# A chunk mask moved from TensorE to VectorE, and new begin, first quad and end in an encoder block with experts

### Which function is being tuned?

```python
def diff_attn_block(q1, q2, k1, k2, v, t0, lam):
    mask = (s // CHUNK)[None, :] <= (t // CHUNK)[:, None]
    def probs(q, k):
        sc = jnp.einsum('bhqd,bhkd->bhqk', q, k).astype(jnp.float32) / math.sqrt(d)
        return jax.nn.softmax(jnp.where(mask, sc, -jnp.inf), axis=-1)
    attn = probs(q1, k1) - lam * probs(q2, k2)
    return jnp.einsum('bhqk,bhkd->bhqd', attn.astype(v.dtype), v)

def reference(...):
    h = rmsnorm(x, mix_norm_g[l])
    proj = h @ w_in[l]
    ...
    merged = (jax.nn.sigmoid(g_sb) * (o_sb @ w_branch_sb[l])
              + jax.nn.sigmoid(g_da) * (o_da @ w_branch_diff[l]))
    x = x + merged @ w_out[l]
    h2 = rmsnorm(x, ffn_norm_g[l])
    # per expert: (silu(x @ w_gate) * (x @ w_up)) @ w_down
    x = x + hierarchical_moe(h2, w_group_router[l], w_expert_router[l], w_gate[l], w_up[l], w_down[l])
    return rmsnorm(x, final_norm_g)
```

### Which lines change?

- Attention: the four matmuls per head that added the chunk mask to the scores go; VectorE adds it in PSUM with two operations.
- Begin: eight more matmuls on the identity before the first pieces.
- End of the dense part: VectorE adds the first row half of the last column block when its own matmuls are done.
- First quad: ScalarE copies the first four column groups of x to contiguous tiles for the gather; the gathers stand in smaller parts between the matmuls of the first gate chunks; VectorE, not ScalarE, takes columns 4 to 7.
- End: the two halves of each of the last four chunks have their own semaphores, and the first half of the next block is multiplied before the combination of this one. The final sum of squares is one reduction, ScalarE starts its last squares one add earlier, and the first row half is scaled and stored in two parts.

```diff
--- before.py
+++ after.py
@@ -244,6 +244,7 @@
     selG = temp(TB * P).rearrange("p (m n) -> p m n", m=TB)
     selWT = temp(T)
     hidden, hT4 = (temp(512) for _ in range(2))
+    x_first = [v.rearrange("q (m c p) -> q m c p", m=TB, c=2) for v in (hT4, hidden)]
     outJ = at(B_X + TEMPS - 2048, 2048).rearrange("p (m d) -> p m d", m=TB)
 
 
@@ -306,6 +307,8 @@
     s_e, s_hS = sem("silu_ready"), sem("hidden_ready")
     s_ht, s_hT = sem("hidden_turned"), sem("hiddenT_ready")
     s_yn = sem("y_bank_done")
+    s_last0, s_xc = sem("last_piece_first_rows_done"), sem("first_chunks_copied")
+    s_half = [sem(f"last_chunk{n}_half_landed") for n in range(4)]
     s_yd, s_ya = sem("y_by_dve"), sem("y_by_act")
     s_comb, s_add = sem("combined"), sem("added")
     s_fss, s_xg = sem("final_squares"), sem("times_final_gain")
@@ -479,7 +482,7 @@
                     for c in range(2):
                         src = w_down_q[bass.ds(q, 1), :, :, 2 + c, e * 512:(e + 1) * 512].rearrange(
                             "q p e n -> p (q e) n")
-                        sp.dma_start(slot[:, :, c, :], src).then_inc(landed[s], 16)
+                        sp.dma_start(slot[:, :, c, :], src).then_inc(s_half[e] if c == 0 else landed[s], 16)
 
         load_quad(0)
         sp.wait_ge(s_steps, 3)
@@ -487,12 +490,12 @@
         with sp.Fori(1, last) as it:
             load_quad(it)
         load_quad(last, final=True)
-        for m in range(TB):
+        for n, (m, c0, width) in enumerate(((0, 0, 512), (0, 512, 512), (1, 0, 1024))):
             for k in range(2):
-                sp.wait_ge(s_out[k], m + 1)
-                cols = slice(k * 1024, (k + 1) * 1024)
+                sp.wait_ge(s_out[k], n + 1)
+                cols = slice(k * 1024 + c0, k * 1024 + c0 + width)
                 sp.dma_start(out_rows[:, m, cols], outS[:, m, cols]).then_inc(s_store, 16)
-        sp.wait_ge(s_store, 16 * 2 * TB)
+        sp.wait_ge(s_store, 16 * 6)
 
     @block.gpsimd
     def _(pool):
@@ -562,7 +565,7 @@
                                       src[:, m, c * P:(c + 1) * P], ident)
             mm.then_inc(s_turned, 1)
 
-        def piece(i, c, kc, banks, start, stop):
+        def piece(i, c, kc, banks, start, stop, first_half=None):
 
             pe.wait_ge(s_wl, i * PT + (c + 1))
             b = c % AHEAD
@@ -571,6 +574,8 @@
                 pe.matmul(o, xH[:, kc, cols], wH[b], start=start, stop=False)
                 pe.matmul(o, xL[:, kc, cols], wH[b], start=False, stop=False)
                 mm = pe.matmul(o, xH[:, kc, cols], wL[b], start=False, stop=stop)
+                if m == 0 and first_half is not None:
+                    mm.then_inc(first_half, 1)
             mm.then_inc(s_pu, 1)
 
 
@@ -593,6 +598,8 @@
             turn_rows(x0, j, 4 + j % 4)
 
         turn_x(0)
+        for _ in range(8):
+            pe.matmul(ps[:, 7, 0:P], ident, ident, start=True, stop=True)
         pe.wait_ge(s_gtT, 1)
 
         for c in range(PT):
@@ -665,13 +672,8 @@
             for mp, r in enumerate(halves):
                 pe.matmul(ps[:, 5 + mp, 0:128], qkT_da[r, 0, 0:P], qkT_da[r, 1, 0:P], start=True, stop=True)
             for mp, r in enumerate(halves):
-                pe.matmul(ps[:, 5 + mp, 128:384], qkT_da[r, 0, P:T], qkT_da[r, 1, :], start=False, stop=True,
+                mm = pe.matmul(ps[:, 5 + mp, 128:384], qkT_da[r, 0, P:T], qkT_da[r, 1, :], start=False, stop=True,
                           skip_group_check=True)
-            for mp in range(2):
-                pe.matmul(ps[:, 5 + mp, 0:128], ident16[:], mask16[:, 1, :], start=False, stop=True,
-                          skip_group_check=True)
-                mm = pe.matmul(ps[:, 5 + mp, 256:384], ident16[:], mask16[:, 1, :], start=False, stop=True,
-                               skip_group_check=True)
             mm.then_inc(s_sc, 1)
             for p in range(4, 9):
                 gate_piece(p)
@@ -808,7 +810,8 @@
                     piece(12, c, c // 2, (bank, bank + 2), c < 2, c >= PT - 2)
                 else:
                     bank = 4 + c // KC
-                    piece(13, c, c % KC, (bank, bank + 2), c % KC == 0, c % KC == KC - 1)
+                    piece(13, c, c % KC, (bank, bank + 2), c % KC == 0, c % KC == KC - 1,
+                          s_last0 if c == PT - 1 else None)
 
         for m in range(TB):
             pe.wait_ge(s_x2, 7 + m)
@@ -848,13 +851,18 @@
         def step(it, final=False):
 
 
-            def gather(b, ks=range(4)):
+            def gather(b, ks=range(4), signal=True, ahead=False):
                 for k in ks:
                     bank = 3 if b == 0 and k < 2 else 4 + b
+                    if not ahead and b == 1 and k >= 2:
+                        bank = 6
                     for m in range(TB):
-                        mm = pe.matmul(ps[:, bank, k * P:(k + 1) * P], x_chunks[:, m, 4 * b + k, :], selG[:, m, :],
+                        rows = x_chunks[:, m, 4 * b + k, :]
+                        if not ahead and b == 0:
+                            rows = x_first[k // 2][:, m, k % 2, :]
+                        mm = pe.matmul(ps[:, bank, k * P:(k + 1) * P], rows, selG[:, m, :],
                                        start=(m == 0), stop=(m == 1), skip_group_check=True)
-                if ks.stop != 2 or b == 0:
+                if signal:
                     mm.then_inc(s_gath, 1)
 
             def combine(k):
@@ -871,31 +879,48 @@
                 pe.wait_ge(s_sel, 1)
                 pe.wait_ge(s_yd, 1)
                 pe.wait_ge(s_ya, 1)
+                pe.wait_ge(s_xc, 1)
                 gather(0, range(0, 2))
-                keep_busy(8)
+                pe.wait_ge(s_xc, 2)
+                gather(0, range(2, 3), signal=False)
+                keep_busy(4)
 
             for i in range(4):
 
                 half, up = i // 2, i % 2
-                if i == 0:
-                    pe.wait_ge(s_xd, 3 * it + 1)
+                if isinstance(it, int):
+                    if i == 0:
+                        pe.wait_ge(s_xd, 1)
+                    elif i == 2:
+                        pe.wait_ge(s_xd, 5)
+                elif i == 0:
+                    pe.wait_ge(s_xd, 3 * it + 3)
                 elif i == 2:
-                    pe.wait_ge(s_xd, 3 * it + 3)
+                    pe.wait_ge(s_xd, 3 * it + 5)
                 if isinstance(it, int) and i == 0:
                     mlanded(pe, it, 0)
                 else:
                     for e in range(QUAD):
                         mlanded(pe, it, 4 * i + e)
                 for c in range(8):
-                    if isinstance(it, int) and i == 0 and c == 2:
-                        gather(0, range(2, 4))
-                        gather(1, range(0, 2))
-                    if i == 0 and c == 2:
-                        pe.wait_ge(s_xd, 3 * it + 2)
-                    if isinstance(it, int) and i == 0 and c == 4:
-                        gather(1, range(2, 4))
-                    if c == 4 and up == 0:
-                        pe.wait_ge(s_xa, 2 * it + (half + 1))
+                    if isinstance(it, int) and i == 0:
+                        if c == 2:
+                            gather(0, range(3, 4))
+                            gather(1, range(0, 1), signal=False)
+                            pe.wait_ge(s_xd, 2)
+                        if c == 4:
+                            gather(1, range(1, 2))
+                            gather(1, range(2, 3), signal=False)
+                            pe.wait_ge(s_xd, 3)
+                        if c == 6:
+                            gather(1, range(3, 4))
+                            pe.wait_ge(s_xd, 4)
+                    if not isinstance(it, int) and i == 0 and c == 2:
+                        pe.wait_ge(s_xd, 3 * it + 4)
+                    if c == 4 and i == 0 and not isinstance(it, int):
+                        pe.wait_ge(s_xa, 2 * it)
+                    if c == 4 and i == 2:
+                        pe.wait_ge(s_xa, 2 * it + 1)
                     if isinstance(it, int) and i == 0 and c in (2, 4, 6):
                         mlanded(pe, it, c // 2)
                     kc = 8 * half + c
@@ -927,15 +952,15 @@
                 pe.wait_ge(s_yd, 2 * it + 1)
                 pe.wait_ge(s_ya, 2 * it + 1)
                 pe.wait_ge(s_add, 8 * it + 4)
-                gather(0, range(0, 2))
-                gather(0, range(2, 4))
+                gather(0, range(0, 2), ahead=True)
+                gather(0, range(2, 4), ahead=True)
                 for b in range(1, 4):
-                    gather(b)
+                    gather(b, ahead=True)
             pe.wait_ge(s_hT, it + 1)
             pe.wait_ge(s_sw, it + 1)
             if not final:
-                pe.wait_ge(s_xd, 3 * it + 6)
-                pe.wait_ge(s_xa, 2 * it + 4)
+                pe.wait_ge(s_xd, 3 * it + 8)
+                pe.wait_ge(s_xa, 2 * it + 3)
 
             def down(c, n):
 
@@ -967,10 +992,14 @@
```

(51 more changed lines are left out.)

### Where does the old version spend its time?

How to read it: one execution, slowest core, us unless ns; L and a number is a source line. 1 busy time by engine, 2 the same in 40 slices (tenths; PEclk the granted TensorE clock), 3 DMA queues, 4 the chain that set the end, 5 groups by cost and what they waited for, 6 DMA issues and landing times.

```text
span 1620.6 us, 18545 instructions
## 1 busy us (share of the span) xinstructions
PE 1282.8 (79%) x7038; PEld 818.5 (51%) x7038; DVE 540.0 (33%) x1024; ACT 416.6 (26%) x800; POOL 37.2 (2%) x62
## 2 busy tenths in 40 slices
PE   8999999999999999999747647647648648558445
PEld 7888888887887888856214214114114115124111
DVE  5655558766767666421200200200200201101003
ACT  4544445656566555411000000000000000000001
POOL 2000001010000000000000000000000000000001
PEclk9999999999999999999978878869778879879778
DMA  9655545444434656799999999999999999999996
GB/s 334 226 193 207 190 173 208 156 156 147 149 138 150 246 188 233 295 374 431 431 430 432 429 432 432 430 432 432 430 432 432 429 433 432 430 433 431 430 428 247
DMA packets 77340, 529.14 MB, mean 327 GB/s; under 512 B 4624, under 2 KB 5344, under 8 KB 53616
## 3 DMA queue, kind: packets, MB, share of 16 engines
q1 hardware_dynamic: 76528, 524.88, 79.2%
q0 software_dynamic: 768, 3.65, 0.6%
HBM read 526.42 MB, written 2.10 MB: 326 GB/s over the span
## 4 chain that ended last, share of the span: by engine, by line
PE 58%; DMA 37%; DVE 2%; SPq 1%; issue 1%; ACT 1%; DVEq 0%; ACTq 0%
DMA arena<-in_w_up 21%; PE ps L571 13%; PE ps L573 12%; DMA arena<-in_w_down 12%; PE ps L572 12%; PE ps L903 9%; PE ps L943 5%; DMA arena<-in_w_gate 3%; SPq L476 1%; PE ps L855 1%; PE ps L867 1%; PE ps L561 0%; PE ps L834 0%; DVE split L1015 0%; PE ps L777 0%
## 5 line engine op out<-in xcount | busy, mean ns | idle before, releaser
L903 PE MATMUL ps<-arena,late 128*32 128x512 f32 x1776 | 276.6, 705 | 154.1 <-DMA arena<-in_w_up 152.8
L1015 DVE TENSOR_TENSOR split<-arena,split 128x512 fp32r<-128x512 f32 x448 | 307.1, 694 | 227.3 <-ACT split L1522 225.0
L571 PE MATMUL ps<-split 128*128 128x512 f32 x896 | 359.4, 401 | 4.8 <-DVE split L1015 2.7
L573 PE MATMUL ps<-split 128*128 128x512 f32 x896 | 351.2, 392 | 0.0
L572 PE MATMUL ps<-split 128*128 128x512 f32 x896 | 350.8, 392 | 0.0
L1522 ACT CAST split<-arena 128x512 fp32r<-128x512 f32 x448 | 274.7, 622 | 269.1 <-PE ps L573 268.2
L903 PE MATMUL ps<-late 128*32 128x512 f32 x264 | 133.0, 677 | 93.0 <-DMA arena<-in_w_gate 93.0
L903 PEld LDWEIGHTS ps<-arena,late 128*32 128x32 f32 x1776 | 70.5, 127 | 262.8 <-issue 173.7
L571 PEld LDWEIGHTS ps<-split 128*128 128x128 f32 x896 | 169.3, 189 | 39.4 <-issue 4.1
L573 PEld LDWEIGHTS ps<-split 128*128 128x128 f32 x896 | 169.2, 189 | 36.8
L572 PEld LDWEIGHTS ps<-split 128*128 128x128 f32 x896 | 169.5, 189 | 32.6
(11 more groups left out here) (259 smaller groups left out, 644.0 us busy)
## 6 DMA issues: line engine op xcount, KB each, us to landing
arena<-in_w_up SPq DMA_DIRECT2D x61, 2048.0 KB, 20.0
arena<-in_w_down SPq DMA_DIRECT2D x52, 2048.0 KB, 23.3
arena<-in_w_gate SPq DMA_DIRECT2D x48, 2048.0 KB, 21.3
arena<-in_w_in SPq DMA_DIRECT2D x39, 2048.0 KB, 7.5
late<-in_w_gate SPq DMA_DIRECT2D x15, 2048.0 KB, 13.0
arena<-in_w_out SPq DMA_DIRECT2D x8, 2048.0 KB, 7.7
late<-in_w_down SPq DMA_DIRECT2D x8, 2048.0 KB, 15.1
arena<-in_w_branch_sb SPq DMA_DIRECT2D x4, 2048.0 KB, 7.8
```

The lines of the kernel that those rows point to most:

```text
L571: pe.matmul(o, xH[:, kc, cols], wH[b], start=start, stop=False)
L573: mm = pe.matmul(o, xH[:, kc, cols], wL[b], start=False, stop=stop)
L903: mm = pe.matmul(ps[SLOTS * e:SLOTS * e + SLOTS, up, :], xgT[:, kc, SLOTS * e:SLOTS * e + SLOTS], expert_words(it, i, e, c), start=(kc == ...
L1015: dve.tensor_tensor(wL[b], piece_of_ring(c), wH[b].bitcast(F32), ALU.subtract).then_inc(s_wl, 1)
```

### How long did it take before?

| | us |
|---|---|
| time, median of 3 (lowest, highest) | 1621.22 (1619.38, 1622.51) |
| the profiled execution's own time; its span | 1622.48; 1620.6 |

### What was predicted before the run?

TensorE was taken to bound the dense stages, expert weights from about 720 to 1599.5 us, then TensorE alone. Attention 0, dense end -0.7, first quad -2.5 and kernel end -2.7 sum to -5.9 us: 1615.3 us, range 1611.5 to 1619.0.

### What happened to the run time?

New time over old: 0.9977, so close to no change.

The changed kernel takes 1616.84 us (median of 11 runs, 1616.28 to 1618.79) against 1621.95 us (median of 11, 1618.50 to 1622.57). The ratio is 0.9977, with a 95% interval of 0.9969 to 0.9986: faster by 0.23%. The ratio is worth 3.7 us (2.3 to 5.0); the two medians lie 5.1 us apart. The runs of the kernel before fall into two groups, 1618 to 1620 and 1621 to 1623 us, and its median depends on how many runs are of which: 27 and 19 later runs of the same kernel had medians of 1619.38 and 1619.44 us. The profiled executions span 1615.0 us and 1620.6 us, and that of the kernel before (1622.48) is of the upper group; so 5.6 us between the two traces is more than the ratio says.

The account below looks back on a forecast made before the run.

Parts of the forecast that it names:

- net 0: Attention heads: 2 to 3 us from removed mask matmuls, eaten by TensorE stalls of 0.2 to 0.3 us per head; ±2 us.
- a fuller stream of weights: First expert group, around 705 to 720 us: shorter gathers free slots 2 to 5 us earlier, filling 2.5 us of stream gaps.
- the new order of the matmuls: Kernel end: the next half chunk's matmuls cover the copies of y between down-projection and combine, giving about 2 us.
- The smaller rest: Dense part's end: earlier first add, 0.7 us; kernel end: earlier squares, one sum less, smaller first store, 0.7 us.

### Why was the prediction right in its total and wrong in three of its terms?

The kernel became faster by 0.23% (0.9977, interval 0.9969 to 0.9986; medians 1616.84 us against 1621.95). Faster had been forecast, with 1615.3 us and a range of 1611.5 to 1619.0. The direction and the time held, but the saving was forecast too large: 5.9 us of 1621.2, 0.36%, where the ratio is worth 3.7 us (2.3 to 5.0). That it came so near is in part luck: an error of about 4 us in the attention and one of about 1 us at the end were met by some 1.5 us at the begin that the forecast had left out, and by the clock.

**Main cause.** Three gains outweigh one loss. The first quad (the first group of four experts), with its shorter gathers, gives 2.4 us: with the old one put back, the weights that TensorE next waits for land at 739.8 us instead of 736.9, 0.55 us of which was there before the gathers, and the ratio rises from 0.9977 to 0.9993 (0.9984 to 1.0003). The eight matmuls at the begin give some 1.5 us: without them the sums of the first head start at 291.9 and 292.4 us in two traces, with them at 290.3 to 290.9 in three, and the ratio without them is 0.9994 (0.9984 to 1.0003). Both intervals touch that of the changed kernel, so the microseconds are those of the traces. The finer end of the dense part and of the kernel gives some 1.6 us between the two traces (0.6 at the last projection add, 0.4 up to the last combination, 0.65 in the last sums and stores). Against that stands the mask on VectorE, 0.52 us in each of eight heads, 4.2 us: alone, it makes the kernel slower, 1.0022 of the time before (1.0012 to 1.0031).

These come to some 1.3 us won, which is less than the 3.7 of the ratio. The rest is not shown. It may be the clock: at two waits, the end of the heads and the end of the first quad's gathers, it fell to half in the trace of before and not in the one after, which is 1.65 and 1.1 us of the 5.6 us between them. With the old gathers the second wait was 1.3 us and half clock came behind it in two of three traces; with the new ones it was 0.5 us and in all five traces the next 80 matmuls took 8.91 us, the full pace.

**The mask: "net 0" was wrong.** Moving the mask was forecast to come to nothing: 2 to 3 us won by 32 matmuls fewer, and against it stalls of 0.2 to 0.3 us per head, because VectorE's split of the softplus seemed to lie ready 0.7 us before TensorE needs it and the adds take 0.9. The matmuls started 0.06 us apart, 0.23 us per head, and taking them out shortened nothing. The two chains that meet at the suffix sums show it. In one head before, these rows of the timeline stand in order:

```profile
425.36 0.49 PE L666 MATMUL ps<-arena 64*128 64x128 f32 x4
...
426.22 0.23 PE L671 MATMUL ps<-mask,ident 128*128 128x128 bf16 x1
426.28 0.22 PE L673 MATMUL ps<-mask,ident 128*128 128x128 bf16 x1
...
427.58 0.62 ACT L1593 ACTIVATE arena<-arena,cell 128x384 f32<-128x384 f32 x1
428.10 0.61 ACT L1522 CAST split<-arena 128x512 fp32r<-128x512 f32 x1
428.74 0.69 DVE L1015 TENSOR_TENSOR split<-arena,split 128x512 fp32r<-128x512 f32 x1 [1.93 <-ACT split L1522]
...
432.22 0.56 DVE L1132 TENSOR_TENSOR sums_split<-arena,sums_split 128x384 fp32r<-128x384 f32 x1
...
433.35 0.28 PE L681 MATMUL ps<-sums_split 128*128 128x256 f32 x1
```

And the same head after:

```profile
424.93 0.49 PE L673 MATMUL ps<-arena 64*128 64x128 f32 x4
...
428.31 0.69 DVE L1044 TENSOR_TENSOR split<-arena,split 128x512 fp32r<-128x512 f32 x1 [1.93 <-ACT split L1559]
428.92 0.89 DVE L1156 TENSOR_TENSOR ps<-ps,cst 128x256 f32<-128x256 f32 x2
429.84 0.43 DVE L1157 TENSOR_REDUCE cell<-ps 128x2 f32<-128x256 f32 x1
...
432.72 0.56 DVE L1165 TENSOR_TENSOR sums_split<-arena,sums_split 128x384 fp32r<-128x384 f32 x1
...
433.34 0.38 PE L683 MATMUL ps<-sums_split 128*128 128x256 f32 x1 [0.42 <-DVE sums_split L1165]
```

VectorE's part of the weight piece (L1015, after L1044: what the rounding left) starts 3.38 us after the scores in both (428.74 - 425.36, 428.31 - 424.93), since it waits for ScalarE, which stands behind its four steps on the stick-breaking scores (the last is the logarithm, L1593) and not behind the mask matmuls. From there the split of the softplus (L1132, after L1165) ends 4.04 us later before (432.78) and 4.97 us later after (433.28): the two adds, 0.93 us with their gaps. Before, TensorE started its sums 0.57 us after the split was done; after, 0.06 us. So 0.51 us of slack was there, not 0.7, and 0.93 - 0.51 = 0.42 us was lost in this stretch, of 0.52 per head. The other 0.10 us lies in the sums themselves: the second of them starts 0.22 us after the first (433.56), before 0.11 (433.46). The 0.23 us that TensorE saved only made it come to the wait earlier. With the mask back on TensorE and all else as changed, no wait for the split is left and the period per head is 28.01 us again, against 28.53. A shorter add shows the proportion: one add of 0.69 us in place of two of 0.44 brought the period per head from 28.53 to 28.33 us.

On the add's length the Trainium skill ("VectorE: DVE Perf Modes", section "Why PSUM operands drop a tier") says that fp32 operands in PSUM run at the plain rate of that engine. The trace agrees: the add of 512 elements in PSUM takes 0.69 us, as long as VectorE's part of a piece, which has as many elements and no operand in PSUM, and 256 elements more cost 0.26 us (0.69 - 0.43).

**The begin: left out.** The forecast's sum has no term for the eight matmuls at the begin. The granted clock of the kernel before gives no hint of them, since it reads 1.00 there (row of 11 to 12 us, columns as busy us of the engines, granted clock, DMA share, GB/s):

```profile
11.00:12.00 1.00, 1.00 (x4) 0.81 (x3) 0.23 (x1) 0.00 (x0) 0.00 (x0) 1.00 0.89 289
```

The durations read otherwise, before and then after:

```profile
10.14 0.63 PE L572 MATMUL ps<-split 128*128 128x512 f32 x1
10.56 0.63 PE L573 MATMUL ps<-split 128*128 128x512 f32 x1
```

```profile
9.46 0.40 PE L575 MATMUL ps<-split 128*128 128x512 f32 x1
9.69 0.40 PE L576 MATMUL ps<-split 128*128 128x512 f32 x1
```

Before, the matmuls of 512 columns took 0.63 us each and started 0.43 us apart from 10.1 to 14.8 us, against 0.40 and 0.23 with the eight matmuls in the wait. With the eight matmuls alone left out of the changed kernel the trace also shows the granted clock at 0.50 from 11 to 14 us. The Trainium skill ("TensorE: Matmul & The Clock Gate", section "Wait — 56ns, not 53.3ns?") gives 426.7 ns from start to start for 512 columns at 1.2 GHz and 215.7 ns at 2.4 GHz; the trace agrees with the first (0.43 us) and has 0.23 us for the second.

**The first quad: right.** 2.5 us had been forecast for a fuller stream of weights, and 2.4 us is what the old gathers cost when put back. The gathers fell from 7.63 to 6.14 us and the wait behind them from 1.27 to 0.51 us. The traces of before and after differ by 3.5 us here, since the clock had also fallen to half in the one of before (12.33 us for 96 matmuls, 10.63 at full clock).

**The end: 2 us for the new order of the matmuls, 0.4 measured between the two traces.** The stretch from the last landing of down weights to the last combination fell from 27.7 to 27.3 us; over seven traces it is 27.7 and 27.9 with the old order and 26.6 to 27.3 with the new one, so the gain is 0.4 to 1.3 us. The copies of y (the results of the down projection, copied out of PSUM by column block) were to be hidden by the next half chunk's matmuls. TensorE did get these matmuls in, but the copies of blocks 2 and 3 stood behind squares in the fixed order of VectorE and ScalarE: the squares start at 1595.99 us and the copy of block 2 only at 1597.35, though the group of matmuls that begins with its last ones started at 1595.16. With both copies moved ahead of the squares, that stretch fell to 25.4 us. The smaller rest (last add 0.6 us, end 0.65 us, against 0.7 each) came as forecast.

**What stays open.** TensorE waits 1.93 us at the end of the heads in every trace. Behind that wait the clock fell to 0.50 in three traces (the kernel before, the one with the mask back on TensorE, the one with a single add) and stayed at 1.00 in five. It is worth about 1.6 us (some eight matmuls 0.43 us apart in place of 0.23) and is part of the 5.6 us between the two first traces. The length of the wait does not decide it, nor which engine adds the mask, since it fell with the single add on VectorE too. But all five traces without the fall have the two adds, and none of the three with it; and the wait ended at 500.05, 503.08 and 503.09 us in these three and between 504.23 and 506.24 in the five. With one trace per kernel the two can't be told apart, nor from chance. If it goes with the adds, they spare 1.6 us here of what they cost in the heads. That would fit the times: with the mask put back on TensorE the changed kernel took 1614.12 us, a gain of 2.7 and not of 4.2. Nor was it tried to put the two adds behind VectorE's split of the softplus, which does not need them. The Trainium skill ("TensorE: Matmul & The Clock Gate", section "What's actually happening") says that the clock's changes at the start differ from run to run of one kernel. The traces agree as far as they go: in the three without the eight matmuls at the begin, each of another kernel, the half pace there ends at 12.6, 14.0 and 14.8 us. The two groups of times of the kernel before, some 3 us apart, fit that, but there is no trace of its lower group.

### What carries over to other kernels?

Work moved from a busy engine to a less busy one is priced at the next place where the two meet: measure there how long the receiving engine's result lay ready, and count the saving of the giving engine only if it is not the one that waits. Here the slack was 0.51 us, the added work 0.93, and the saving worth nothing. When an order of matmuls is changed to cover a copy, look at what stands ahead of that copy on its own engine.

### What did the runs show that was not expected?

- The granted clock read 1.00 over the begin of the kernel before while matmuls started 0.43 us apart, the pace of half clock. In the run without the begin's matmuls, the same pace came with a reading of 0.50. In the trace with the mask alone it was 0.50 too. At the start, durations tell more than that column.
- Eight small matmuls in a 2.7 us wait went with the full pace afterwards in all five traces that have them, worth some 1.5 us. The waits at 502 and 713 us of the kernel before each had a half clock behind them, and waits just as long in other traces did not.
